# Expert products of the first 64 slots in two column halves of 512 instead of four strips of 256

## The diff under test

The first 64 slots become two groups side by side: each group owns two partition quarters, and each of its quarters takes half of the columns of a product (512 of 1024) in one product. A bank of 512 columns then holds gates in its first 256 columns and ups in the other 256, for both groups. The third group of the wide experts keeps four strips of 256 columns; its gate and up products read two runs of 128 columns. The rows of the packed weights are put in another order on the host. VectorE turns the activations with four transposes of 64 partitions, across partitions, and one more for the third group, in place of one. The results leave the banks in four operations of 512 columns in place of eight of 256, with four more for the third group as before.

```diff
--- before.py
+++ after.py
@@ -450,17 +450,16 @@
 
             return x[:, t, :].rearrange("p (r k) -> p k r", k=KD)[:, k]
 
-        def gate_bank(b, g):
-
-            return ps[(4 if g == 2 else 2) + b % 2][:, g % 2 * 256:g % 2 * 256 + 256]
-
-        def result_bank(g):
-
-            return ps[g // 2][:, g % 2 * 256:g % 2 * 256 + 256]
+        def quadrant(n):
+
+            return slice(n * SLOTS, (n + 1) * SLOTS)
 
         def results_of(wide):
 
-            return [(g, s) for g in range(groups_of(wide)) for s in range(STRIPS)]
+            near = [(g, 2 * g + half, ps[0][quadrant(2 * g + half), :], slice(half * 512, (half + 1) * 512))
+                    for g in range(2) for half in range(2)]
+            far = [(2, s, ps[1][quadrant(s), 0:256], slice(s * 256, (s + 1) * 256)) for s in range(STRIPS)]
+            return near + (far if wide else [])
 
         def rstd(m, t):
             return stat[:, m, 6 + t:7 + t]
@@ -843,10 +842,9 @@
             def silu(i, b, wide):
                 if not isinstance(i, int) or i or b:
                     act.wait_ge(h_ready, i * N_EB + b)
-                gates = ps[2 + b % 2][:, :].rearrange("p (g n c) -> p g n c", g=2, n=2)[:, :, 0]
-                last = nc.scalar.activation(sg[:, 0:2 * STRIP].rearrange("p (g c) -> p g c", g=2), gates, ACT.Silu)
+                last = nc.scalar.activation(sg[:, 0:2 * STRIP], ps[2 + b % 2][:, 0:2 * STRIP], ACT.Silu)
                 if wide:
-                    last = nc.scalar.activation(sg[:, 2 * STRIP:3 * STRIP], gate_bank(b, 2)[:, 0:STRIP], ACT.Silu)
+                    last = nc.scalar.activation(sg[:, 2 * STRIP:3 * STRIP], ps[4 + b % 2][:, 0:STRIP], ACT.Silu)
                 last.then_inc(silu_ready, 1)
 
             def results(i, parity, wide):
@@ -854,10 +852,8 @@
                 act.wait_ge(spots_ready, i + 1)
                 if not isinstance(i, int) or i:
                     act.wait_ge(placed, added_before(i))
-                for g, s in results_of(wide)[0::2]:
-                    of, to = slice(s * SLOTS, (s + 1) * SLOTS), slice(g * SLOTS, (g + 1) * SLOTS)
-                    last = nc.scalar.activation(y_rows[to, s * 256:(s + 1) * 256], result_bank(g)[of, :], ACT.Copy,
-                                                scale=slot_gate[of, parity, g:g + 1])
+                for g, tile, bank, cols in results_of(wide)[0::2]:
+                    last = nc.scalar.activation(y_rows[quadrant(g), cols], bank, ACT.Copy, scale=slot_gate[quadrant(tile), parity, g:g + 1])
                 last.then_inc(y_act_ready, 1)
 
             def keep_place(i, slots):
@@ -1300,27 +1296,29 @@
                 dve.wait_ge(silu_ready, i * N_EB + b + 1)
                 if not isinstance(i, int) or i or b:
                     dve.wait_ge(strips_ready, i * N_EB + b)
-                ups = ps[2 + b % 2][:, :].rearrange("p (g n c) -> p g n c", g=2, n=2)[:, :, 1]
-                last = nc.vector.tensor_tensor(h[:, 0:2 * STRIP].rearrange("p (g c) -> p g c", g=2),
-                                               sg[:, 0:2 * STRIP].rearrange("p (g c) -> p g c", g=2), ups, ALU.mult)
+                last = nc.vector.tensor_tensor(h[:, 0:2 * STRIP], sg[:, 0:2 * STRIP], ps[2 + b % 2][:, 2 * STRIP:4 * STRIP], ALU.mult)
                 if wide:
                     last = nc.vector.tensor_tensor(h[:, 2 * STRIP:3 * STRIP], sg[:, 2 * STRIP:3 * STRIP],
-                                                   gate_bank(b, 2)[:, STRIP:2 * STRIP], ALU.mult)
+                                                   ps[4 + b % 2][:, STRIP:2 * STRIP], ALU.mult)
                 last.then_inc(h_ready, 1)
                 dve.wait_ge(h_ready, i * N_EB + b + 1)
-                n = groups_of(wide)
-                nc.vector.transpose(hT_x[:, b % 2, :, 0:n * SLOTS].rearrange("p c (g j) -> p g c j", j=SLOTS),
-                                    h[:, 0:n * STRIP].rearrange("p (g c j) -> p g c j", g=n, j=SLOTS)).then_inc(strips_ready, 1)
+                if wide:
+                    nc.vector.transpose(hT_x[:, b % 2, :, NEAR:WIDE], h[:, 2 * STRIP:3 * STRIP].rearrange("p (c j) -> p c j", j=SLOTS))
+                for part in range(2):
+                    for g in range(2):
+                        last = nc.vector.transpose(hT_x[part * 64:(part + 1) * 64, b % 2, :, quadrant(g)],
+                                                   h[g * 64:(g + 1) * 64, part * STRIP:(part + 1) * STRIP]
+                                                   .rearrange("p (c j) -> p c j", j=SLOTS))
+                last.then_inc(strips_ready, 1)
 
             def results(i, parity, wide):
 
                 dve.wait_ge(unit_used, U_MOE + (i + 1) * UE)
                 if not isinstance(i, int) or i:
                     dve.wait_ge(placed, added_before(i))
-                for g, s in results_of(wide)[1::2]:
-                    of, to = slice(s * SLOTS, (s + 1) * SLOTS), slice(g * SLOTS, (g + 1) * SLOTS)
-                    last = nc.vector.tensor_scalar(y_rows[to, s * 256:(s + 1) * 256], result_bank(g)[of, :],
-                                                   slot_gate[of, parity, g:g + 1], None, ALU.mult)
+                for g, tile, bank, cols in results_of(wide)[1::2]:
+                    last = nc.vector.tensor_scalar(y_rows[quadrant(g), cols], bank, slot_gate[quadrant(tile), parity, g:g + 1],
+                                                   None, ALU.mult)
                 last.then_inc(y_dve_ready, 1)
 
             def add_placed(before):
@@ -1826,17 +1824,26 @@
                     else:
                         q = 2 * quarter_of(kind, half) + k
                         first, final = True, q == KD - 1
-                    for g in range(groups_of(wide)):
-                        slots = slice(g * SLOTS, (g + 1) * SLOTS)
+                    for g in range(2):
+                        for part in range(2):
+                            tile, at = quadrant(2 * g + part), k * D + part * 512
+                            if kind == "down":
+                                into, tokens = ps[0][tile, :], hT_x[:, b % 2, q, quadrant(g)]
+                            else:
+                                into, tokens = ps[2 + b % 2][tile, :], xg[:, q, quadrant(g)]
+                            last = nc.tensor.matmul(into, tokens, where[:, at:at + 512], start=first and q == 0,
+                                                    stop=final, skip_group_check=True)
+                    if wide:
                         for s in range(STRIPS):
-                            own = slice(s * SLOTS, (s + 1) * SLOTS)
                             if kind == "down":
-                                into, tokens = result_bank(g)[own, :], hT_x[:, b % 2, q, slots]
+                                at = k * D + s * 256
+                                into, tokens, weights = ps[1][quadrant(s), 0:256], hT_x[:, b % 2, q, NEAR:WIDE], where[:, at:at + 256]
                             else:
-                                into, tokens = gate_bank(b, g)[own, :], xg[:, q, slots]
-                            at = (k * STRIPS + s) * 256
-                            last = nc.tensor.matmul(into, tokens, where[:, at:at + 256], start=first and q == 0 and g != 1,
-                                                    stop=final, skip_group_check=True)
+                                at = k * D + s % 2 * 512
+                                into = ps[4 + b % 2][quadrant(s), 0:256].rearrange("p (m c) -> p m c", m=2)
+                                tokens = xg[:, q, NEAR:WIDE]
+                                weights = where[:, at:at + 512].rearrange("p (m c) -> p m c", m=2)[:, :, s // 2 * STRIP:(s // 2 + 1) * STRIP]
+                            last = nc.tensor.matmul(into, tokens, weights, start=first and q == 0, stop=final, skip_group_check=True)
                 return last
 
             def banks_free(i):
@@ -2030,11 +2037,11 @@
     for j, (kind, b, half) in enumerate(MOE_SEQ):
         for e in range(E):
             if kind == "down":
-                rows = arrays["moe_w_down"][0, e, b * EB:(b + 1) * EB].reshape(STRIPS, STRIPS, SLOTS, D)[:, 2 * half:2 * half + 2]
+                rows = arrays["moe_w_down"][0, e, b * EB:(b + 1) * EB].reshape(STRIPS, STRIPS, SLOTS, D)[[0, 2, 1, 3], 2 * half:2 * half + 2]
                 expert_units[e, :, j] = rows.transpose(0, 2, 1, 3).reshape(P, UNIT)
             else:
                 k = 2 * quarter_of(kind, half)
-                both = [arrays["moe_w_" + name][0, e, :, b * EB:(b + 1) * EB].reshape(P, KD, STRIPS, STRIP)[:, k:k + 2]
+                both = [arrays["moe_w_" + name][0, e, :, b * EB:(b + 1) * EB].reshape(P, KD, 2, 2 * STRIP)[:, k:k + 2]
                         for name in ("gate", "up")]
                 expert_units[e, :, j] = np.stack(both, axis=3).reshape(P, UNIT)
     return units, expert_units.reshape(E, P, UE * UNIT)
```

## The program it belongs to

```python
D_MODEL = 1024
SEQ = 256
N_EXPERTS = 8
TOP_K = 2
D_FF_EXPERT = 7 * D_MODEL // 2

def swiglu(h, w_gate, w_up, w_down):
    return (jax.nn.silu(h @ w_gate) * (h @ w_up)) @ w_down

def moe_swiglu(h, w_router, w_gate, w_up, w_down):
    logits = (hf @ w_router).astype(jnp.float32)
    top_val, top_idx = lax.top_k(logits, TOP_K)
    gates = jax.nn.softmax(top_val, axis=-1)
    ...
    def run_block(args):
        tok, gate, e = args
        y = swiglu(hf[tok], w_gate[e], w_up[e], w_down[e])
        return y * gate[:, None].astype(y.dtype)
    ...
    out = jnp.zeros((N, D), h.dtype).at[buf_tok].add(y.reshape(cap, D).astype(h.dtype))
```

## Where the time went without the edit

| | |
|---|---|
| median of 3 runs | 1331.94 us (1331.4 to 1333.7) |
| the profiled execution's own time | 1332.74 us |
| its span | 1330.9 us |
| TensorE busy | 1299.6 us, 98% of the span, 17646 matmul records |
| VectorE, ScalarE busy | 492.5 us, 300.5 us |
| moved by DMA | 442.71 MB |
| loads of expert units, 2048 KB (two units each) | 33.9 to 35.0 us from issue to landing |

### One profiled run, no edit

The page is one execution under the profiler, slowest core; times in us unless marked ns, Lnnn a source line. Parts: engine busy times, 40 slices in busy tenths (PEclk is TensorE's granted clock), DMA queues, the critical chain, the costliest instruction groups (busy, mean ns, idle before and its releaser), DMA issues.

```text
span 1330.9 us, 38064 instructions
## 1 busy us (share of the span) xinstructions
PE 1299.6 (98%) x17646; PEld 915.9 (69%) x17646; DVE 492.5 (37%) x869; ACT 300.5 (23%) x477; POOL 66.6 (5%) x70
## 2 busy tenths in 40 slices
PE   7999999999999999999999999999999999999985
PEld 7999999878888885565565565565565565656552
DVE  6987978975555552102111112102121103012101
ACT  5455455654444450001000001001000001001001
POOL 1511111010000000000000000000000000000000
PEclk9999999999999999999999999999999999999998
DMA  9544454457665569999999999999999999999993
GB/s 359 203 168 156 152 191 175 144 172 285 249 253 221 190 264 365 388 391 410 426 420 427 422 420 425 424 423 425 425 420 426 424 421 426 424 422 425 425 398 122
DMA packets 46980, 442.71 MB, mean 333 GB/s; under 512 B 5776, under 2 KB 7696, under 8 KB 11360
## 3 DMA queue, kind: packets, MB, share of 16 engines
q1 hardware_dynamic: 43872, 434.91, 80.7%
q0 software_dynamic: 2512, 4.76, 1.1%
q10 hardware_dynamic: 432, 0.54, 0.1%
HBM read 437.57 MB, written 2.62 MB: 331 GB/s over the span
## 4 chain that ended last, share of the span: by engine, by line
PE 86%; DMA 7%; DVE 3%; ACT 1%; issue 1%; SPq 1%; ACTq 0%; DVEq 0%
PE bank L1838 51%; PE bank L474 9%; PE bank L476 9%; PE bank L475 9%; DMA raw_more<-in_expert_units 6%; PE bank L1860 2%; DVE w_lo L422 1%; DVE rot L1045 1%; DMA raw<-in_units 1%; PE bank L1816 1%; PE bank L1617 1%; PE bank L1632 1%; PE bank L1599 1%; PE bank L1791 1%; ACT w_hi L417 0%
## 5 line engine op out<-in xcount | busy, mean ns | idle before, releaser
L1304 DVE TENSOR_TENSOR h<-sg,bank 128x256 f32<-128x256 f32 x56 | 23.6, 421 | 631.3 <-ACT sg L849 257.7
L422 DVE TENSOR_TENSOR w_lo<-raw,w_hi 128x2048 fp32r<-128x2048 f32 x70 | 161.1, 2304 | 58.5 <-ACT w_hi L417 58.3
L847 ACT ACTIVATE sg<-bank 128x256 f32<-128x256 f32 x56 | 21.5, 384 | 693.0 <-PE bank L1838 693.0
L417 ACT ACTIVATE w_hi<-raw 128x2048 fp32r<-128x2048 f32 x71 | 135.9, 1914 | 85.8 <-PE bank L476 80.0
L1838 PE MATMUL bank<-raw_more,xg 128*32 128x256 f32 x2560 | 144.1, 379 | 4.1 <-DMA raw_more<-in_expert_units 4.1
L474 PE MATMUL bank<-w_hi,a_hi 128*128 128x256 f32 (+1 forms) x400 | 136.3, 341 | 1.8 <-DVE w_lo L1006 0.7
L476 PE MATMUL bank<-w_hi,a_lo 128*128 128x256 f32 (+1 forms) x400 | 133.8, 335 | 0.0
L475 PE MATMUL bank<-w_lo,a_hi 128*128 128x256 f32 (+1 forms) x400 | 133.6, 334 | 0.0
L1838 PE MATMUL bank<-w_raw,xg 128*32 128x256 f32 x2208 | 124.2, 379 | 0.5 <-DMA w_raw<-in_expert_units 0.5
L1838 PEld LDWEIGHTS bank<-raw_more,xg 128*32 128x32 f32 x2560 | 82.0, 110 | 62.0 <-DMA raw_more<-in_expert_units 5.6
L474 PE MATMUL bank<-a_hi,w_hi 128*128 128x256 f32 x368 | 105.8, 288 | 0.3 <-DVE w_lo L1006 0.3
(11 more groups left out here) (265 smaller groups left out, 1669.4 us busy)
## 6 DMA issues: line engine op xcount, KB each, us to landing
raw_more<-in_expert_units SPq DMA_DIRECT2D x41, 2048.0 KB, 34.1
w_raw<-in_expert_units SPq DMA_DIRECT2D x38, 2048.0 KB, 34.6
raw<-in_units SPq DMA_DIRECT2D x71, 1024.0 KB, 4.8
raw<-in_expert_units SPq DMA_DIRECT2D x25, 2048.0 KB, 35.0
extra<-in_expert_units SPq DMA_DIRECT2D x14, 2048.0 KB, 33.9
a_raw<-in_expert_units SPq DMA_DIRECT2D x12, 2048.0 KB, 34.2
aside_raw<-in_expert_units SPq DMA_DIRECT2D x15, 1024.0 KB, 32.6
y_raw<-in_expert_units SPq DMA_DIRECT2D x15, 1024.0 KB, 34.8
```

Source lines behind the costliest of these rows:

```text
L417: nc.scalar.activation(w_hi[:, u % SPLIT, :], where, ACT.Copy).then_inc(hi_ready, 1)
L422: nc.vector.tensor_tensor(w_lo[:, u % SPLIT, :], home(u)[0], w_hi[:, u % SPLIT, :].bitcast(F32), ALU.subtract).then_inc(lo_ready, 1)
L847: last = nc.scalar.activation(sg[:, 0:2 * STRIP].rearrange("p (g c) -> p g c", g=2), gates, ACT.Silu)
L1304: last = nc.vector.tensor_tensor(h[:, 0:2 * STRIP].rearrange("p (g c) -> p g c", g=2), sg[:, 0:2 * STRIP].rearrange("p (g c) -> p g c", g= ...
```

## A guess before measuring

The prediction took the stream of weights, its bytes unchanged, to set the finish. Only the first expert's 0.5 us counted, the other terms being idle or hidden: sum -0.5 us, 1331.3 us expected, range 1328.5 to 1333.6.

## Timing with the edit

The kernel now needs 0.54% less time.

The changed kernel takes 1325.0 us (median of 4 runs, 1323.7 to 1325.1) against 1331.9 us (1331.4 to 1333.7): ratio 0.9946, 95% interval 0.9931 to 0.996. It is 6.9 us faster; 0.6 us had been forecast, from terms that add up to 0.5. The profiled execution took 1325.0 us, with a span of 1323.2 us.

The account below looks back on a forecast made before the run.

Parts of the forecast that it names:

- the stream of weights sets the end: End of the chain: last load lands 44.69 us after issue, TensorE busy only 13.90 of 20 us; bytes do not change.
- TensorE sheds about 4 us: While experts run: about 5,150 records go, saving TensorE about 4 us, nearly all beside a saturated queue, so idle time.
- The price of a record: TensorE's matmul records: each costs two cycles, 0.8 ns, and the rest is columns, which stay.
- the prediction's own way to a faster kernel: TensorE: a record costs several times 0.8 ns, giving 1328 us; faster by over 0.2%, by any way, had chance 0.17.
- The first expert would gain 0.5 us: First, wide expert, where freed slots seem to pace the stream: 16 records fewer in each of 42 units, 0.5 us.
- the prediction's other way to a faster kernel: The early stream gains more than 0.5 us, giving 1328 us; faster by over 0.2%, by any way, had chance 0.17.
- The added transposes are hidden: VectorE before the last block: perhaps 1 us more, hidden because TensorE has other work from 1304.89 to 1312.32.
- the strongest way to a slower kernel: Third group's gate and up products in five wide experts: 30 us more TensorE, giving 1345 us; slower had chance 0.08.

Follow-up runs that it names:

- changed, repeated: The changed kernel with four, then eight, empty TensorE instructions ahead of each product of the first 64 slots, which did not reach the chip: 1325.1 and 1324.7 us.

## Looking back

### Why the prediction was wrong

**What is shown: the gain comes from TensorE's instruction stream.** The prediction said that the stream of weights sets the end, that its bytes do not change, and that the time therefore stays. The first two are right. What missed is the step to "therefore": the DMA engines do not carry weights alone, and the prediction put what else they carry at nothing. TensorE's instructions come over the same engines (one fewer on weights while such a packet runs, 14.95 against 15.95), 252 to a packet, and the change cut the packets from 141 to 100. That made the kernel 6.9 us faster.

The table counts, in the DMA packet records of each trace, the packets on queue 8, and says when all 16 engines, and when the last eight, run out of weights. A record names no engine, so the number of weight packets (4 KB or more) under way, averaged over 1 us, stands for the engines: "16 until" is where it falls through 12, "8 until" where it falls through 4. Beside them stand the landing of the last gate and up load and the median time. The lighter kernel is the one before with an eighth of the columns of the second group's down products left out; the heavier one is the changed kernel with half of the third group's down products 288 columns wide in four wide experts; "2 additions" are operations on a spare register ahead of each product of the first 64 slots:

```
                                      packets  16 until  8 until  lag   lands   time
before                                  141     1293.8   1311.9  18.0  1299.5  1331.9
before, TensorE lighter by 1.5/expert   141     1293.0   1311.5  18.5  1300.5  1331.6
changed, products cut in two again      141     1294.0   1312.1  18.1  1299.6  1331.7
changed + 2 additions a product         120     1292.7   1306.3  13.6  1294.3  1328.8
changed + 2 additions, wide experts     113     1294.3   1307.3  13.0  1294.8  1326.9
changed                                 100     1294.2   1305.8  11.5  1293.3  1325.0
changed, repeated                       100     1292.6   1304.6  12.0  1293.4  1325.1
changed, repeated                       100     1294.3   1305.9  11.6  1293.5  1324.7
changed, TensorE heavier                100     1293.6   1304.9  11.3  1292.0  1324.8
```

The time goes with the packets and not with TensorE's pace. The lighter and the heavier kernel show it best. Over the six experts between the first and the last both took the same time, their waits for loads included, 611.3 us, and they issued their last gate and up load at almost the same time, 1253.9 and 1252.9 us; with 141 packets it landed at 1300.5 us and the kernel took 1331.6, with 100 it landed at 1292.0 and the kernel took 1324.8. So an earlier issue of that load (3.8 us earlier in the changed kernel) is not the cause either: in the four traces with 100 packets it was issued between 1249.6 and 1252.9 us, and the one issued last landed first. With each 512-column product of the changed kernel cut into two of 256 and all else as changed, so 141 packets, it took 1331.7 us. With instructions added that do no array work and leave a wide expert at 113.5 us, 13 packets on top of 100, it took 1326.9 us; this last step is small beside the spread, and weighs by its lag of 13.0 us, where the four traces with 100 packets have 11.3 to 12.0, and by its five executions, all above the four of the heavier kernel timed with it. The kernel with 120 packets had narrow experts 2.3 us longer too, so its 3.8 us are not all the packets'.

**How packets so few can count.** The last loads of experts landed as the last eight engines ran out of weights (the very last at 1311.8 us before, beside 1311.9 for the engines, and at 1306.1 after, beside 1305.8): here the last load was done when the slowest engines were. Eight engines lag behind the other eight, 18 us at the end before and 11.5 after, while all sixteen look equally full until 1293 us. The instruction packets ride on lagging engines. In the stretch where only those eight still move weights, one instruction packet falls, and while it lasts (at 1303.5 us before) the mean number of engines on weights is 7.08, with 8.06 in the microsecond ahead of it and 8.06 in the one behind. In five other traces such a packet lowers the number in the same way, from between 8.06 and 8.13 to between 7.06 and 7.08; in the other three more than eight engines still had weights when it came. The eight engines that end first fit this too: they ended between 1292.6 and 1294.3 us in all nine traces, without any order by the number of packets. That the removed packets were spread evenly over the eight is taken from this and not shown by any record. The records of instruction packets between the start of the experts and the end of their stream last 114.1 us in all before and 72.3 after; shared by eight engines that is 5.2 us less for each, and the lag shrank by 6.5 us. The page of the kernel before had the term in sight: queue 8 with 0.7% of 16 engines' time is 9.3 us of all of them, and twice that if half of them carry it.

An engine that brings instructions serves no weights meanwhile: while an instruction packet runs between 700 and 1200 us of the kernel before, 14.95 engines are on weights, and 15.95 otherwise. TensorE's own pace stayed with more of them: a wide expert took 113.5 us with 100, 113 and 120 packets. The end of the stream did not: 41 packets were worth 6.9 us.

**TensorE sheds about 4 us, which become idle time: right as to the size, and that it buys nothing.** Its busy time fell by 4.4 us, from 1299.6 to 1295.2. The price of a record was put at 0.8 ns, a term that no run shows and that the 0.5 us of the sum rests on too; what the runs show is a wide expert that lost 672 records and 0.42 us, 0.6 ns each. Its idle time did not grow, as the stream ended earlier by more: the rest of the span fell from 31.3 to 28.0 us. That the shed time does not count is shown by the lighter kernel: 1.5 us less work in each of seven experts, and 1331.6 us. So the prediction's own way to a faster kernel, a record that costs several times 0.8 ns, did not come about.

**The first expert would gain 0.5 us, as its stream waits for free slots: too small to tell.** The experts' products began at 501.5 us before and 502.3 after, and the placing of the first one's results, in the second's first block, came at 620.9 and 621.2, so the first expert was 0.4 us shorter. Its stream moved 46.2 MB before and 46.4 after between 500 and 620 us, 0.5 us of it at 424 GB/s. That this reached the end is not shown, and the 1.5 us that the lighter kernel took from its first expert, with all the others, did not; a faster early stream, the prediction's other way to a faster kernel, does not carry the 6.9 us.

**The added transposes are hidden: right.** Each of the four takes 0.30 us, yet from the landing of the last gate and up load to the products that place the last results it is 17.2 us before and after.

**The third group's products, reading two runs of 128 columns, would lose a quarter of their pace and bring 1345 us (the strongest way to a slower kernel): did not happen.** Their records take 379 ns as before, and the wide experts got shorter (113.93 to 113.51 us).

**What stays open.** Why just eight engines lag, and what makes the rest of their lag: 69 instruction packets remain within the experts of the changed kernel, 72.3 us, 9.0 us on each of eight, and the lag is 11.5. Also the last 1.3 us between 5.2 and 6.5, and why the steps are uneven: from 100 packets to 120 the lag grew by about 2 us, from 120 to 141 by 4.4. The profiled spans differ by 7.7 us, more than the 6.9 of the medians: from the last products to the end the kernel before took 14.2 us and the changed one 12.7, a part that lies between 12.6 and 13.5 in the other seven traces without any order in it, and is laid to spread and not to the change.

### What to carry to other kernels

In this kernel, bound by a full DMA stream, the instructions were part of the stream. In another of the kind, look up the packets of the instruction queue (141 here), multiply by the time of one (1.05 us), and divide by the engines that carry them, taken here as eight of sixteen. Fewer and wider products paid here though TensorE's time for a wide expert fell by 0.4 us only: 10,300 instructions and 41 packets fewer were 6.9 us, 0.17 us a packet. A DMA share of 1.0 said here that the engines were full, not that they finished together: it was 1.01 between 700 and 800 us, and eight engines ended 18 us after the others; the fall to 0.85 at the end shows that.

### What was not expected of the hardware

- Eight of the 16 DMA engines ran 18 us behind the others at the end of a stream of some 800 us, and in six traces the instruction packet that fell in the last stretch took one of these eight from the weights (from 8.06 to 8.13 engines on weights to 7.06 to 7.08).
- Register additions between TensorE's products were free only up to a point. Two ahead of each product of 512 columns left a wide expert at 113.5 us and made a narrow one 2.3 us longer (80.7 to 83.0); four made a narrow one 146.0 us, 65 us for 1,344 additions, 49 ns each, and the kernel 1682.4 us.
- With four products on the four partition quarters a matmul record of 256 columns took 54.1 ns of TensorE's time (768 records in 41.58 us), and doubling the columns saved only 0.6 ns for each record that went (672 records and 0.42 us in a wide expert). The array's time here was columns, not products.
